# Head pairs of the second block with the next pair's projection between their steps, and the products of two heads in turn

## The edit

The weights of the second block's projection are laid out pair by pair. The first six chunks run ahead; the chunks of pair u + 1 stand between the steps of pair u (`more(0)` to `more(5)` on all three engines), and in the last pair two partial output chunks of 18 matmuls each stand there instead. Queries, keys and values are read straight from `gates`, without staged copies; the factor 1/8 goes into the copy out of the bank. The pair's steps use other banks, the values of both kinds are turned and copied together, and the results are written to `f_hi` and `f_lo`. The loops over chunks and pairs of this part are written out instead of run by the engines' loop instructions. In both blocks the products of two heads are issued in turn. The ring of the experts' weights begins with two buffers from `f_hi`, then the four slots, then the other two.

```diff
--- before.py
+++ after.py
...
@@ -201,8 +199,9 @@
         raw_x = [zone[:, i * ROW:(i + 1) * ROW] for i in range(2)]
         raw_x += [raw[:, i, :, :].rearrange("p k m -> p (k m)") for i in range(SLOTS)]
         raw_x += [flat(h)[:, i * ROW:(i + 1) * ROW] for i in range(2)]
-        wx_hi, wx_lo = [[flat(f)[:, i * ROW:(i + 1) * ROW] for i in range(4)]
+        wx_hi, wx_lo = [[flat(f)[:, i * ROW:(i + 1) * ROW] for i in (0, 1)]
                         + [w[:, i, :, :].rearrange("p k m -> p (k m)") for i in range(SLOTS)]
+                        + [flat(f)[:, i * ROW:(i + 1) * ROW] for i in (2, 3)]
                         for f, w in ((f_hi, w_hi), (f_lo, w_lo))]
         gate_row, up_row = probs[:, 0:ROW], probs[:, ROW:2 * ROW]
         silu_col = probs[:, 2 * ROW:2 * ROW + 512]
...
@@ -569,15 +565,15 @@
                     next_chunk(0)
                     pe.wait_ge(ret_rot, u * 2 + 2)
                     bank = [[0, 1, 4], [5, 2, 3]]
-                    for j in range(2):
-                        p = slice(64 * j, 64 * j + 64)
-                        if j == 1:
-
+                    for t, (t0, tn) in enumerate(TILES):
+                        if t == 1:
                             pe.wait_ge(v_ready, u * 2 + 2)
-                        for t, (t0, tn) in enumerate(TILES):
+                        for j in range(2):
+                            p = slice(64 * j, 64 * j + 64)
                             mm = pe.matmul(ps[bank[j][t]][0:tn, 0:TOK], k_rot[p, t0:t0 + tn], q_rot[p, :],
                                            start=True, stop=True)
-                        mm.then_inc(scores, 1)
+                            if t == 2:
+                                mm.then_inc(scores, 1)
                     next_chunk(1)
                     for j in range(2):
                         pe.wait_ge(decayed, u * 2 + j + 1)
@@ -627,14 +623,14 @@
                         pe.wait_ge(a_rot, l + 1)
                         pe.wait_ge(a_v, l + 1)
                         pe.wait_ge(a_qrot, u + (l + 1))
-                        for j in range(2):
-                            p = slice(64 * j, 64 * j + 64)
-
-                            pe.wait_ge(a_lo, u * 2 + (j + 1))
-                            for t, (t0, tn) in enumerate(TILES):
+                        pe.wait_ge(a_lo, u * 2 + 2)
+                        for t, (t0, tn) in enumerate(TILES):
+                            for j in range(2):
+                                p = slice(64 * j, 64 * j + 64)
                                 mm = pe.matmul(ps[3 * j + t][0:tn, 0:TOK], q_rot[p, t0:t0 + tn], k_rot[p, :],
                                                start=True, stop=True)
-                            mm.then_inc(a_scores, 1)
+                                if t == 2:
+                                    mm.then_inc(a_scores, 1)
                         reto_chunk(i, 2 * q)
                         for j in range(2):
                             pe.wait_ge(a_prob, u * 2 + j + 1)
@@ -646,13 +642,14 @@
...
-                        for j in range(2):
-                            p = slice(64 * j, 64 * j + 64)
-                            pe.wait_ge(a_ptc, u * 2 + j + 1)
-                            for k, (k0, kn) in enumerate(TILES):
+                        pe.wait_ge(a_ptc, u * 2 + 2)
+                        for k, (k0, kn) in enumerate(TILES):
+                            for j in range(2):
+                                p = slice(64 * j, 64 * j + 64)
                                 mm = pe.matmul(ps[3 * j][p, 0:TOK], v_tok[0:kn, 0, k, p], prob_t[0:kn, j, k, :],
                                                start=k == 0, stop=k == 2)
-                            mm.then_inc(a_o, 1)
+                                if k == 2:
+                                    mm.then_inc(a_o, 1)
...
@@ -676,52 +673,83 @@
                 post_norm(l, 1)
 
 
-            with pe.Fori(0, 6) as i:
-                group(i + G_QKV, i * 2 + A_QKV, X, SEQ, (x1_lo, 0))
-
-
-            def stage_values(u, kind):
-
-                pe.wait_ge(s_val, u * 2 + (kind + 1))
-                for t in range(2):
-                    mm = pe.matmul(ps[2 + kind][:, t * 128:(t + 1) * 128],
-                                   raw_v[:, kind, t * 128:(t + 1) * 128], sq[:, IDENT, :], start=True, stop=True)
-                mm.then_inc(s_vt, 1)
+            def qkv_chunk(n):
+
+                chunk(G_QKV + n // SLOTS, n % SLOTS, n % 2, A_QKV + n // 2, X, range(KT), SEQ,
+                      split_k=(x1_lo, 0) if n == 0 else None)
+
+            def in_gates(n):
+
+                pe.wait_ge(acc_free[n % 2], A_QKV + n // 2 + 2)
+                return gates[:, n, 0:SEQ]
+
+            def out_part(c, ks, last):
+
+                if not last:
+                    pe.wait_ge(split_ready, G_OUT * SLOTS + (c + 1 + SLOTS))
+                    pe.wait_ge(acc_free[c], A_OUT + 1)
+                for i, k in enumerate(ks):
+                    pe.matmul(lin[c][:, 0:SEQ], w_lo[:, c, k, :], f_hi[:, 8 + k, 0:SEQ],
+                              start=not last and i == 0, stop=False)
+                    pe.matmul(lin[c][:, 0:SEQ], w_hi[:, c, k, :], f_lo[:, 8 + k, 0:SEQ], start=False, stop=False)
+                    mm = pe.matmul(lin[c][:, 0:SEQ], w_hi[:, c, k, :], f_hi[:, 8 + k, 0:SEQ],
+                                   start=False, stop=last and i == len(ks) - 1)
+                if last:
+                    mm.then_inc(chunk_done, 1)
+
+            halves = (slice(0, 64), slice(64, 128))
 
             def head_output(u, kind, ready, weights_t):
 
-
-                pe.wait_ge(s_v, u * 2 + (kind + 1))
-                for j in range(2):
-                    p = slice(64 * j, 64 * j + 64)
-                    pe.wait_ge(ready, u * 2 + (j + 1))
-                    pe.matmul(ps[4 - kind][p, 0:SEQ], v_tok[:, kind, 0, p], weights_t[:, j, 0:SEQ],
+                pe.wait_ge(s_v, u + 1)
+                pe.wait_ge(ready, u * 2 + 2)
+                for j, p in enumerate(halves):
+                    pe.matmul(ps[4 + kind][p, 0:SEQ], v_tok[:, kind, 0, p], weights_t[:, j, 0:SEQ],
                               start=True, stop=False)
-                    mm = pe.matmul(ps[4 - kind][p, 128:SEQ], v_tok[:, kind, 1, p], weights_t[:, j, SEQ:384],
+                for j, p in enumerate(halves):
+                    mm = pe.matmul(ps[4 + kind][p, 128:SEQ], v_tok[:, kind, 1, p], weights_t[:, j, SEQ:384],
                                    start=False, stop=True)
                 mm.then_inc(s_o, 1)
 
-            with pe.Fori(0, PAIRS) as u:
-                for kind in range(2):
-                    stage_values(u, kind)
-                for j in range(2):
-                    p = slice(64 * j, 64 * j + 64)
-                    q, k = staged_q[0], staged_k[0]
-                    pe.wait_ge(s_stage, u * 2 + 1)
+            for n in range(6):
+                qkv_chunk(n)
+            for u in range(PAIRS):
+                def more(c):
+                    if u + 1 < PAIRS:
+                        qkv_chunk(6 * u + 6 + c)
+                    elif c in (4, 5):
+                        if c == 4:
+                            pe.wait_ge(s_lo, 6)
+                        out_part(c - 4, (0, 1, 2, 4, 5, 6), False)
+
+                q, k = in_gates(6 * u), in_gates(6 * u + 1)
+                if u > 0:
+                    pe.wait_ge(s_rs, u * 2)
+                for j, p in enumerate(halves):
                     pe.matmul(ps[j][:, 0:SEQ], k[p, 0:128], q[p, 0:SEQ], start=True, stop=True)
+                for j, p in enumerate(halves):
                     pe.matmul(ps[j][:, SEQ:384], k[p, 128:SEQ], q[p, 128:SEQ], start=True, stop=True)\
                         .then_inc(s_z, 1)
+                q, k = in_gates(6 * u + 3), in_gates(6 * u + 4)
+                pe.wait_ge(bias_s, 32)
                 for j in range(2):
-                    p = slice(64 * j, 64 * j + 64)
-                    q, k = staged_q[1], staged_k[1]
-                    pe.wait_ge(s_stage, u * 2 + 2)
-
-                    pe.wait_ge(bias_s, 32)
-                    pe.matmul(lin[j][:, 0:384], sq[:, FLIP, :], at(head_bias, u * 2 + j, 384),
+                    pe.matmul(ps[2 + j][:, 0:384], sq[:, FLIP, :], head_bias[:, u * 2 + j, :],
                               start=True, stop=False)
-                    pe.matmul(lin[j][:, 0:128], q[p, 0:128], k[p, 0:128], start=False, stop=False)
-                    pe.matmul(lin[j][:, 128:384], q[p, 128:SEQ], k[p, 0:SEQ], start=False, stop=True)\
+                for j, p in enumerate(halves):
+                    pe.matmul(ps[2 + j][:, 0:128], q[p, 0:128], k[p, 0:128], start=False, stop=False)
+                for j, p in enumerate(halves):
+                    pe.matmul(ps[2 + j][:, 128:384], q[p, 128:SEQ], k[p, 0:SEQ], start=False, stop=True)\
                         .then_inc(d_S, 1)
+                if u > 0:
+                    pe.wait_ge(s_y, u * 2)
```

(118 more changed lines are left out.)

## What the kernel has to compute

```python
def retention_dir(q, k, v, log_gamma, include_diag):      # first block, per head
    ...
    s = jnp.einsum('bhncd,bhnkd->bhnck', q, k) * decay_in[:, None]
    o_in = jnp.einsum('bhnck,bhnke->bhnce', s, v)
    ...
def stick_breaking_attention(q, k, v):                    # second block, kind 0
    ...
        z = jnp.einsum('bhqd,bhkd->bhqk', qblk, k).astype(jnp.float32) * scale
        ...
        log_beta = jax.nn.log_sigmoid(z)
        log_1m = jnp.where(causal, jax.nn.log_sigmoid(-z), 0.0)
        between = lax.cumsum(log_1m, axis=3, reverse=True) - log_1m
        a = jnp.where(causal, jnp.exp(log_beta + between), 0.0)
        return jnp.einsum('bhqk,bhkd->bhqd', a.astype(v.dtype), v)
...
def dilated_branch(q, k, v, rel_bias, window, dilation):  # second block, kind 1
    ...
    logits = jnp.where(valid, logits + bias[None, :, None, None], NEG_INF_2)
    m = logits.max(-1, keepdims=True)
    p = jnp.exp(logits - m)
    denom = p.sum(-1, keepdims=True)
    o = jnp.einsum('bhrnqk,bhrnkd->bhrnqd', p.astype(vv.dtype), vv).astype(jnp.float32) / denom
...
def token_mixer(x, w_in, g_sb, g_dil, w_out, rel_bias):
    proj = jnp.einsum('bsd,de->bse', x, w_in)
    q_sb, k_sb, v_sb, q_dl, k_dl, v_dl = jnp.split(...)
    o_sb = stick_breaking_attention(to_heads(q_sb), to_heads(k_sb), to_heads(v_sb))
    o_dl = dilated_attention(to_heads(q_dl), to_heads(k_dl), to_heads(v_dl), rel_bias)
    y = jnp.concatenate([head_rms_merge(o_sb, g_sb), head_rms_merge(o_dl, g_dil)], axis=-1)
    return jnp.einsum('bse,ed->bsd', y, w_out)
```

## Where the time went without the edit

| what | value |
|---|---|
| time, median of 3 | 1922.85 us |
| time of the profiled execution | 1920.91 us |
| its span in the trace | 1918.8 us |
| mean granted clock of TensorE | 0.942 |
| PE busy | 1746.9 us (91%), 10740 instructions |
| PE weight load busy | 1487.7 us (78%) |
| DVE busy | 1251.6 us (65%), 1965 instructions |
| ACT busy | 1061.6 us (55%), 1609 instructions |
| DMA | 365.69 MB, mean 191 GB/s |
| chain that ended last | PE 75%, DVE 9%, issue 5%, ACT 5%, DVE queue 3%, DMA 2% |

### One profiled run, no edit

How to read it: one execution, slowest core, us unless ns; L and a number is a source line. 1 busy time by engine, 2 the same in 40 slices (tenths; PEclk the granted TensorE clock), 3 DMA queues, 4 the chain that set the end, 5 groups by cost and what they waited for, 6 DMA issues and landing times.

```text
span 1918.8 us, 33494 instructions
## 1 busy us (share of the span) xinstructions
PE 1746.9 (91%) x10740; PEld 1487.7 (78%) x10740; DVE 1251.6 (65%) x1965; ACT 1061.6 (55%) x1609; POOL 4.3 (0%) x10
## 2 busy tenths in 40 slices
PE   6999998899979999988999979776899999999995
PEld 5987667799968978657899979456677777777773
DVE  3456556776754456557767654456589888988884
ACT  5644444443436645444434334543588888888883
POOL 0000000000000000000000000000000000000000
PEclk9999888899989999889999989777899999999997
DMA  6532312254533522215354535013599999999992
GB/s 226 175 121 87 99 55 99 99 181 168 177 132 130 171 90 92 77 45 165 122 184 164 183 134 183 3 36 135 189 369 379 372 377 392 384 374 379 395 375 105
DMA packets 100606, 365.69 MB, mean 191 GB/s; under 512 B 11632, under 2 KB 11760, under 8 KB 100288
## 3 DMA queue, kind: packets, MB, share of 16 engines
q1 hardware_dynamic: 99760, 362.13, 52.1%
q0 software_dynamic: 784, 2.80, 0.5%
HBM read 363.82 MB, written 1.06 MB: 190 GB/s over the span
## 4 chain that ended last, share of the span: by engine, by line
PE 75%; DVE 9%; issue 5%; ACT 5%; DVEq 3%; DMA 2%; ACTq 0%; SPq 0%
PE banks L496 16%; PE banks L498 15%; PE banks L500 15%; PE banks L823 11%; DVE w_lo L1747 3%; DVE f_lo L1747 2%; PE banks L898 2%; PE banks L811 2%; PE banks L578 1%; PE banks L585 1%; PE banks L653 1%; PE banks L841 1%; PE banks L521 1%; PE banks L643 1%; PE banks L831 1%
## 5 line engine op out<-in xcount | busy, mean ns | idle before, releaser
L1308 DVE TENSOR_TENSOR w_lo<-raw,w_hi 128x1024 fp32r<-128x1024 f32 x296 | 361.3, 1223 | 235.7 <-ACT w_hi L941 227.7
L496 PE MATMUL banks<-x_hi,w_lo 128*128 128x272 f32 (+1 forms) x1632 | 480.9, 295 | 26.9 <-DVE x_lo L1322 11.5
L500 PE MATMUL banks<-x_hi,w_hi 128*128 128x272 f32 (+1 forms) x1632 | 474.0, 290 | 0.0
L498 PE MATMUL banks<-x_lo,w_hi 128*128 128x272 f32 (+1 forms) x1632 | 473.3, 290 | 0.0
L941 ACT ACTIVATE w_hi<-raw 128x1024 fp32r<-128x1024 f32 x296 | 311.4, 1054 | 134.6 <-PE banks L500 125.4
L496 PEld LDWEIGHTS banks<-x_hi,w_lo 128*128 128x128 f32 x1632 | 311.4, 191 | 41.2 <-issue 33.8
L498 PEld LDWEIGHTS banks<-x_lo,w_hi 128*128 128x128 f32 x1632 | 311.6, 191 | 0.3
L500 PEld LDWEIGHTS banks<-x_hi,w_hi 128*128 128x128 f32 x1632 | 311.9, 191 | 0.0
L496 PE MATMUL banks<-f_hi,w_lo 128*128 128x272 f32 x704 | 213.9, 304 | 7.7 <-DVE head_y L1492 5.0
L498 PE MATMUL banks<-f_lo,w_hi 128*128 128x272 f32 x704 | 210.3, 299 | 0.0
L500 PE MATMUL banks<-f_hi,w_hi 128*128 128x272 f32 x704 | 210.0, 298 | 0.0
(11 more groups left out here) (292 smaller groups left out, 2436.1 us busy)
## 6 DMA issues: line engine op xcount, KB each, us to landing
raw<-in_weights SPq DMA_DIRECT2D x473, 512.0 KB, 3.4
zone<-in_weights SPq DMA_DIRECT2D x96, 512.0 KB, 5.7
h<-in_weights SPq DMA_DIRECT2D x96, 512.0 KB, 6.1
whole<-in_weights SPq DMA_DIRECT2D x15, 512.0 KB, 7.6
h<-in_h_in SPq DMA_DIRECT2D x1, 1088.0 KB, 5.1
rope_t<-in_rope SPq DMA_DIRECT2D x1, 1088.0 KB, 10.3
probs<-bias_dram POOLq DMA_DIRECT2D x1, 1024.0 KB, 8.5
gain_rows<-in_ln_rows POOLq DMA_DIRECT2D x2, 512.0 KB, 4.9
```

Of the source, the lines that this page charges most:

```text
L496: pe.matmul(lin[bank][:, 0:n], w_lo[:, s, lhs_k + i, :], hi[:, k, 0:n], start=first and i == 0, stop=False)
L498: pe.matmul(lin[bank][:, 0:n], w_hi[:, s, lhs_k + i, :], lo[:, k, 0:n], start=False, stop=False)
L500: mm = pe.matmul(lin[bank][:, 0:n], w_hi[:, s, lhs_k + i, :], hi[:, k, 0:n], start=False, stop=last and i == steps - 1)
L1308: TT(w_lo[:, s, :, :], raw[:, s, :, :], w_hi[:, s, :, :], ALU.subtract).then_inc(split_ready, 1)
```

## On the chip

Faster: a run takes 3.2% less time than it did.

The kernel after takes 1861.32 us, the median of 4 runs (1859.69 to 1863.21), against 1922.6 us (1921.31 to 1925.74) for the kernel before on the same chip: a ratio of 0.9679, 95% interval 0.9663 to 0.9696, or 61.3 us less. The profiled execution has a span of 1859.2 us, against 1918.8.

What follows compares the result with a forecast made beforehand. The prediction took latency to bound the second block's pairs, with engines mostly in turn. From 1923 us it took 35 for the second block and 22 for products in turn, giving 1866 us, range 1846 to 1888.

Steps and rivals of the forecast that it cites:

- Latency sets the end of the second block's pairs.: Second block, four head pairs: 21.2 to 23.0 us each, TensorE busy only 14 to 16, engines working mostly in turn.
- A pair with six chunks takes 29 us, the first six 21, the last pair 24.: Second block's new order: 21 + 3 x 29 + 24 = 132 us against 163 before.
- The floor of 26 us: Second block, a pair with six chunks: 17.4 us of chunks plus some 9 of head products on TensorE at full clock.
- In-order engines add 3 us of waits to the floor, by way of the next chunk's split ahead of the first maximum.: Second block's pairs: DVE stands at the next chunk's split before the first maximum, so 29 us instead of at least 26.
- The reason for the 35 us.: Second block: chunks put into the pairs give 132 us against 163; two output chunks moved into the last pair give 4.
- Products on different halves of the array overlap; twelve score instructions go from 3.41 us to 1.9.: First block's scores: two heads' 64-row products, issued in turn, overlap, so twelve take about 1.9 us instead of 3.41.
- Of 36 us at most, 22 arrive.: First block: products in turn save up to 24 x 1.5 = 36 us; 22 counted, as head waits and softmax chain eat part.
- 24 groups at 1.5 us: First block: scores in eight retention and eight attention pairs, and eight times the attention outputs, each saving up to 1.5 us.
- The way to slower, engines locked at 45 us a pair.: Second block: in-order engines lock each other, 186 us against 163, and alternating gives no overlap: about 1942 us; slower, chance 0.04.

Runs made afterwards that it cites:

- projection first: The kernel after, with all 24 projection chunks ahead of the four pairs and the rest of the change kept: 1879.58 us, ratio 0.9767 to the kernel before.

## Afterwards

### Why the prediction came out right, and where its parts did not

The kernel takes 61.3 us less: 1861.3 against 1922.6 us, a ratio of 0.9679 (0.9663 to 0.9696). The forecast was 1866 us, with 35 us from the second block and 22 from the first; the traces have 40.2 and 19.9, so two misses of opposite sign stand in a sum that is 4 us short.

The main cause, as the runs measured it, is that work of TensorE was put side by side or moved off a chain of waits, in four parts. With the first block's products of two heads in turn alone, the kernel before takes 1903.3 us, 20.5 less. With the whole change but all projection chunks ahead of the pairs it takes 1879.6, so standing between the steps is worth 18.3. With, in addition, the old joints between pairs (value turns first, start only after the last low part is written) it takes 1894.9, so the new joints are worth 15.3. The other 8.4 us, between 1894.9 and 1903.3, are the rest of the second block's edit.

Of these, products in turn are worth 4.0 (undone alone, 1865.4 us), and the traces put some 4 on the staged copies, which lengthened the start of a pair from 2.8 to 4.0 us, three times. Little is left for the two partial output chunks: up to the third output chunk the last pair takes 22.3 us with them (projection first) against 16.7 for a pair without, and the other six output chunks 17.4 against 23.7 for all eight before, 0.7 us less in all. The loop instructions were not run by themselves. The parts were taken off one after the other, so each share holds for that order, and each is good to about 2 us: the second block's unchanged code took 185.1 us in the trace of the kernel before and 187.4 in that of the kernel with the first block's products alone changed.

- *Latency sets the end of the second block's pairs.* Right. Before, a pair took 21 to 23 us with TensorE busy 14 to 16. After, three of the four take 28.2 us with six chunks in them and TensorE busy 26.8, so TensorE's own work now fills 95% of them.
- *A pair with six chunks takes 29 us, the first six 21, the last pair 24.* Measured 28.2, 19.8 and 22.2, so 126.6 us for the stage against the forecast 132. The floor of 26 us (17.4 of chunks, 9 of head products) was nearly right. The 163 us that the forecast set against it began 3.2 us ahead of the first projection matmul; from there it was 159.6.
- *In-order engines add 3 us of waits to the floor, by way of the next chunk's split ahead of the first maximum.* The order is as foreseen: DVE sits idle 4.12 us for the high part of a chunk, the scores' maximum comes only behind it, and the chain that ended last in a pair has DVE's split at 13.0%, the largest share, and ACT's at 7.5%. But TensorE has chunks to do meanwhile and idles only 1.4 us in a pair, not 3. That term was sized too large.
- *The reason for the 35 us.* The prediction put 31 of them (163 to 132 us) down to the interleaving and looked past the joints. This step missed in its reason and not in its sum, which it had built from TensorE's work in the new pair. Chunks between the steps are worth 18 us, and the new joints 15. The diff held the sign of it: the next pair's scores wait for `s_rs` (the reciprocal root) and no longer for the whole tail, and the value turns went behind the scores. With no chunk in it a pair takes 16.8 us in the new form and 21 to 22 us with the old joints. For the kernel with all chunks ahead 1888 us were expected by the same reasoning, and 1879.6 measured. No run has the chunks between the steps with the old joints, so what the interleaving gives without the new joints stays open, and that the sum held is in part luck.
- *Products on different halves of the array overlap; twelve score instructions go from 3.41 us to 1.9.* Right: 1.75 us. The working behind it was loose: it read an overlap only where the heads meet, from 0.94 us for 768 columns against 1.28 one after the other, while the starts in the trace show both heads' products side by side throughout. By the 3.41 us for six products of 272 columns, 768 columns one after the other would take 1.6 us, an estimate. An estimate by the Trainium skill, "TensorEngine Tiling (Array Packing)", Theoretical Speedup (up to twice for a small dimension of at most 64), would be 1.7 us; the trace agrees.
- *Of 36 us at most, 22 arrive.* Right, 20.5, and the loss is where it was put. By the traces the retention scores gave all of their 13 us (1.64 us less from one pair's scores to the next). The attention products gave 6.4 us (with them alone put back the kernel took 1867.8) out of some 26: TensorE's waits in the first layer's attention, for the softmax chain and for the second head's low part, rose from 9.8 to 19.9 us. The prediction had 24 groups at 1.5 us; they saved 1.65 each.
- *The way to slower, engines locked at 45 us a pair.* It did not come about; the three engines, each in its order, passed through the pair in 28.2 us.

### What to carry to other kernels

Where two independent products each use half of the array, issue them in turn, or at least with nothing of full height between them; here it paid in full where other TensorE work follows directly, and was mostly lost to waits where a chain on other engines comes next. When work is put into the gaps of a latency chain, count two gains apart: what the filler hides, and what the new joints take off the chain; a run with the filler moved out shows the second. And release the next round on the last thing that it truly needs (here the reciprocal root), not on the end of the round before.

### What the runs showed of the hardware

- Two heads' products overlap without strict alternation in one case and not in the other: with two products a head (256 and 128 columns) both heads took 0.86 us one head after the other and 0.85 in turn, while three a head (272 columns) took 3.41 us one head after the other and 1.75 in turn. In the first case the second head's first product starts ahead of the first head's second (all 256-column instructions from 1156.91, the 128-column ones from 1157.44), against the program's order. Whether the number or the size of the products decides was not run. A full-height product between the heads' products cost 1.04 us for a pair.
- The clock fell with gaps. With the old joints and no chunk between, TensorE sat idle 2.78 to 2.89 us before a pair. The eight passes of 128 columns behind it then took 2.08 us at a granted clock of 0.50 (the level of 1.2 GHz) in two pairs. In the last pair, after the same idle time, they took 1.16 at 1.00 (2.4 GHz), and the slow passes began behind them. The two middle pairs were granted 0.83 and 0.70. With the new joints and no chunk between, a pair was granted 0.90, and with chunks 1.00. The Trainium skill, "TensorE: Matmul & The Clock Gate", Part 1, says that an idle array runs at 1.2 GHz and a busy one at 2.4; the two durations agree with it, at a ratio of 1.8. Of the 15.3 us of the joints, the longer path is some 8 by the estimate from the timelines (three starts of 1.3 us, four times 1.1 us of value turns), and the rest stands beside the lower clock; no run parts the two.
